# A decoder layer with 32 experts: expert weights in rooms of 4 MB, with two issuing engines

### What is the reference?

```python
def expert_mlp(x, w1, b1, w2, b2):          # x: tokens of one expert, 1024 wide
    u = x @ w1 + b1                         # w1: 1024 x 2048 (8 MB)
    x_glu = jnp.minimum(u[..., ::2], SWIGLU_LIMIT)
    x_lin = jnp.clip(u[..., 1::2], -SWIGLU_LIMIT, SWIGLU_LIMIT)
    return (x_glu * jax.nn.sigmoid(SWIGLU_ALPHA * x_glu) * (x_lin + 1.0)) @ w2 + b2   # w2: 1024 x 1024 (4 MB)

# moe: each token goes to its top 4 of 32 experts, weighted by a softmax of the 4 logits
# y = h + sum over the 4 of gate * expert_mlp(rmsnorm(h), w1[e], b1[e], w2[e], b2[e])
```

### Which lines change?

The ring is used as five rooms of 4 MB. A w1 is two loads of 4 MB and a w2 is one, each with a run of 32 KB for each partition; the first rooms' loads, and the last w2, still come in halves, and half a w1 is handed over to TensorE only with its whole room, except for the first rooms. To keep runs of 32 KB contiguous, a partition holds eight successive rows of w2, so the hidden units are spread over partitions in another order: `up` now picks its columns in fours out of every sixteen, and b1 is loaded in that order with short runs instead of being transposed on TensorE; VectorE rearranges it in four copies. ScalarE issues w2 of all experts but the first and the last, each when the first half of the w1 of the same expert has been used; the sync engine issues all else.

```diff
-PLACE_ORDER = [18, 0, 2, 12, 6, 4, 14, 16, 8, 10]
+ROOM_ORDER = [0, 12, 16, 4, 8]
 for _p in range(EXPERTS // 2):
-    CHUNKS += [("w1", 2 * _p, k) for k in range(4)]
+    CHUNKS += [("w1", 2 * _p, h) for h in range(2)]
     if _p:
-        CHUNKS += [("w2", 2 * _p - 1, j) for j in range(2)]
-    CHUNKS += [("w1", 2 * _p + 1, k) for k in range(4)] + [("w2", 2 * _p, j) for j in range(2)]
-CHUNKS += [("w2", EXPERTS - 1, j) for j in range(2)]
+        CHUNKS += [("w2", 2 * _p - 1, 0)]
+    CHUNKS += [("w1", 2 * _p + 1, h) for h in range(2)] + [("w2", 2 * _p, 0)]
+CHUNKS += [("w2", EXPERTS - 1, 0)]
+def halved(i):
+    return i <= ROOMS or i == len(CHUNKS) - 1
...
+        w1h = w1.rearrange("l e (h p k) c -> (l e) h p (k c)", h=2, p=P)
+        w2e = w2.rearrange("l e (p k) c -> (l e) p (k c)", p=P)
...
             def load_chunk(i):
-                kind, e, k = CHUNKS[i]
-                m = PLACE_ORDER[i % PLACES]
-                room = ring[:, m:m + 2, :].rearrange("p a b -> p (a b)")
+                kind, e, h = CHUNKS[i]
+                sp.dma_start(room(i), w1h[e, h]).then_inc(chunk_in[i % ROOMS][0], 16)
...
-            for i in range(PLACES, len(CHUNKS)):
-                await_used(i - PLACES)
-                load_chunk(i)
+            for i in range(ROOMS, len(CHUNKS)):
+                if CHUNKS[i][0] == "w2" and CHUNKS[i][1] < EXPERTS - 1:
+                    continue
+                if halved(i):
+                    for half in range(2):
+                        await_used(i - ROOMS, half)
+                        load_half(i, half)
+                else:
+                    await_used(i - ROOMS, 1)
+                    load_chunk(i)
...
-            for g in range(4):
-                pool.dma_start(sig_flat[32 * g:32 * g + 32, :], b1[0, :, 512 * g:512 * g + 512]).then_inc(b1_in, 16)
...
+            for g in range(4):
+                pool.dma_start(sig_flat.rearrange("p (e x) -> p e x", e=EXPERTS)[:, 8 * g:8 * g + 8, :],
+                               b1[0, 8 * g:8 * g + 8, :].rearrange("e (p x) -> p e x", p=P)).then_inc(b1_in, 16)
...
--            def b1_to_columns():
--                pe.wait_ge(b1_in, 64)
--                take(N_USES, n_freed, "b1")
--                for gl in range(2):
--                    for k in range(4):
--                        mm = pe.matmul(ps[64 * gl:64 * gl + 64, NB, P * k:P * k + P],
--                                       sig_flat[:, 2 * k + gl:2 * k + gl + 505:8], ident, start=True, stop=True)
--                mm.then_inc(n_ready, 1)
...
+                    columns = ring[:, slot, :].rearrange("p (j q x) -> p q j x", q=4, x=4)
                     for q in range(4):
-                        o, i = 64 * (q % 2), q // 2
-                        columns = ring[:, slot, 1024 * i:1024 * i + 1024].rearrange("p (j a x) -> p a j x", a=2, x=4)
-                        mm = pe.matmul(ps[o:o + 64, i, :].rearrange("p (j x) -> p j x", x=4),
-                                       xeT[:, k, SLOTS * which:SLOTS * (which + 1)], columns[:, q % 2],
+                        o = 64 * (q % 2)
+                        mm = pe.matmul(ps[o:o + 64, q // 2, :].rearrange("p (j x) -> p j x", x=4),
+                                       xeT[:, k, SLOTS * which:SLOTS * (which + 1)], columns[:, q],
                                        start=(k == 0), stop=(k == KD - 1))
...
+            def load_w2(n):
+                i = CHUNK_AT["w2", n, 0]
+                kind, e, h = CHUNKS[i - ROOMS]
+                act.wait_ge(w1_used, KD * e + 4 * h + 4)
+                m = ROOM_ORDER[i % ROOMS]
+                act.dma_start(ring[:, m:m + 4, :].rearrange("p a b -> p (a b)"), w2e[n]
+                              ).then_inc(chunk_in[i % ROOMS][0], 16)
...
             def body(p, first=False, main=False):
+                if main and p:
+                    load_w2(2 * p)
                 copy_u(2 * p, first=first and main)
...
                 gate_sigmoid(2 * p, first=first and main)
+                if main:
+                    load_w2(2 * p + 1)
                 copy_u(2 * p + 1)
...
+            dve.wait_ge(b1_in, 64)
+            raw_b1 = sig_flat.rearrange("p (e h a r g) -> p h g e r a", e=EXPERTS, h=2, a=2, r=2)
+            for h in range(2):
+                for gl in range(2):
+                    dve.tensor_copy(b1T[:, :, gl, 4 * h:4 * h + 4].rearrange("p e (r a) -> p e r a", r=2),
+                                    raw_b1[:, h, gl]).then_inc(b1_turned, 1)
+            dve.wait_ge(b1_turned, 4)
```

More of the change, by code:

```diff
@@ L55 @@
 FIRST_SLOT, STREAM_SLOTS = 6, 6
-PLACE_ORDER = [18, 0, 2, 12, 6, 4, 14, 16, 8, 10]
-PLACES = len(PLACE_ORDER)
+ROOM_ORDER = [0, 12, 16, 4, 8]
+ROOMS = len(ROOM_ORDER)
 TILE_ORDER = [("k", 0)] + [("va", t) for t in range(3)] + [("q", j) for j in range(4)] \
@@ L64 @@
 FIRST_RB = 16
-N_USES = ["n1_column", "vectors"] + [f"norm{j}" for j in range(5)] + ["b1", "keys"] + [f"attend{s}" for s in range(5)] \
+N_USES = ["n1_column", "vectors"] + [f"norm{j}" for j in range(5)] + ["keys"] + [f"attend{s}" for s in range(5)] \
     + [f"gkeys{t}" for t in range(3)] + [f"dv{h}" for h in range(GH)]
@@ L94 @@
 for _p in range(EXPERTS // 2):
-    CHUNKS += [("w1", 2 * _p, k) for k in range(4)]
+    CHUNKS += [("w1", 2 * _p, h) for h in range(2)]
     if _p:
-        CHUNKS += [("w2", 2 * _p - 1, j) for j in range(2)]
-    CHUNKS += [("w1", 2 * _p + 1, k) for k in range(4)] + [("w2", 2 * _p, j) for j in range(2)]
-CHUNKS += [("w2", EXPERTS - 1, j) for j in range(2)]
+        CHUNKS += [("w2", 2 * _p - 1, 0)]
+    CHUNKS += [("w1", 2 * _p + 1, h) for h in range(2)] + [("w2", 2 * _p, 0)]
+CHUNKS += [("w2", EXPERTS - 1, 0)]
 CHUNK_AT = {c: i for i, c in enumerate(CHUNKS)}
+def halved(i):
+    return i <= ROOMS or i == len(CHUNKS) - 1
+LANDED = {}
+for _i in range(len(CHUNKS)):
+    for _h in range(2 if halved(_i) else 1):
+        LANDED[_i, _h] = 1 + max((n for (j, h), n in LANDED.items() if j % ROOMS == _i % ROOMS and h == _h), default=0)
 CONST_AT, _at = {}, 0
@@ L274, in layer @@
             "ident_in", "consts_in", "rows_in", "small_in", "cache_in"))
-        b1_in, norm1_in = sem("b1_in"), sem("norm1_in")
+        b1_in, b1_turned, norm1_in = sem("b1_in"), sem("b1_turned"), sem("norm1_in")
         unit_in = [sem(f"unit_in{m}") for m in range(STREAM_SLOTS)]
@@ L302, in layer @@
         stores, count_ready, slots_moved = sem("stores"), sem("count_ready"), sem("slots_moved")
-        chunk_in = [sem(f"chunk_in{m}") for m in range(PLACES)]
+        chunk_in = [[sem(f"chunk_in{m}{h}") for h in range(2)] for m in range(ROOMS)]
         w1_in = [sem(f"w1_in{k}") for k in range(KD)]
@@ L327, in layer @@
         w1v = w1.rearrange("l e (h p a b) c -> (l e) h a p (b c)", h=2, p=P, a=2, b=2)
+        w1h = w1.rearrange("l e (h p k) c -> (l e) h p (k c)", h=2, p=P)
         w1r = w1.rearrange("l e (h p k) c -> (l e) h k p c", h=2, p=P)
-        w2v = w2.rearrange("l e (i p k) c -> (l e) i p (k c)", i=2, p=P)
-        w2r = w2.rearrange("l e (i p a b) c -> (l e) i a p (b c)", i=2, a=2, b=2, p=P)
-        w2_end = w2[0, EXPERTS - 1].rearrange("(i p k) (c m) -> c i p k m", i=2, p=P, m=512)
+        w2e = w2.rearrange("l e (p k) c -> (l e) p (k c)", p=P)
+        w2v = w2.rearrange("l e (p i k) c -> (l e) i p (k c)", i=2, p=P)
+        w2r = w2.rearrange("l e (p j b) c -> (l e) j p (b c)", b=2, p=P)
+        w2_end = w2[0, EXPERTS - 1].rearrange("(p i k) (c m) -> c i p k m", i=2, p=P, m=512)
         def x_tile(t):
@@ L383, in _, with room, load_half @@
                              ).then_inc(x_again[2], 16)
+            def room(i, half=None):
+                m = ROOM_ORDER[i % ROOMS]
+                slots = (m, m + 4) if half is None else (m + 2 * half, m + 2 * half + 2)
+                return ring[:, slots[0]:slots[1], :].rearrange("p a b -> p (a b)")
             def load_chunk(i):
-                kind, e, k = CHUNKS[i]
-                m = PLACE_ORDER[i % PLACES]
-                room = ring[:, m:m + 2, :].rearrange("p a b -> p (a b)")
+                kind, e, h = CHUNKS[i]
+                sp.dma_start(room(i), w1h[e, h]).then_inc(chunk_in[i % ROOMS][0], 16)
+            def load_half(i, half):
+                kind, e, h = CHUNKS[i]
                 if kind == "w1":
-                    sp.dma_start(room, w1v[e, k // 2, k % 2]).then_inc(chunk_in[i % PLACES], 16)
+                    sp.dma_start(room(i, half), w1v[e, h, half]).then_inc(chunk_in[i % ROOMS][half], 16)
                 elif e < EXPERTS - 1:
-                    sp.dma_start(room, w2v[e, k]).then_inc(chunk_in[i % PLACES], 16)
+                    sp.dma_start(room(i, half), w2v[e, half]).then_inc(chunk_in[i % ROOMS][half], 16)
                 else:
-                    load_end(m, k)
+                    load_end(ROOM_ORDER[i % ROOMS] + 2 * half, half)
             def load_end(m, c):
@@ L399, in load_end, with await_used @@
                                  ).then_inc(w2_last[2 * c + i], 16)
-            def await_used(i):
```

(53 more changed lines are left out.)

### Where does the old version spend its time?

One profiled execution on the slowest core, in us unless ns is written; L12 is line 12 of the kernel. 1 busy time (PEld: TensorE's weight loads), 2 busy tenths in 40 slices (PEclk: granted clock), 3 DMA queues, 4 the chain that ended last, 5 costly groups with the idle time before them and its releaser, 6 DMA issues.

```text
span 1221.2 us, 12735 instructions
## 1 busy us (share of the span) xinstructions
PE 1177.9 (96%) x5455; PEld 531.9 (44%) x5455; DVE 330.4 (27%) x672; ACT 185.8 (15%) x339; POOL 26.8 (2%) x53
## 2 busy tenths in 40 slices
PE   7999999999999999999999999999999999999997
PEld 6676678744333433333333333333333333333333
DVE  2505423624222222222122222222221212121222
ACT  2115321103111111101011111101010101010111
POOL 4201000000000000000000000000000000000000
PEclk9999999999999999999999999999999999999999
DMA  9743152974999999999999999999999999999995
GB/s 284 226 126 123 35 138 68 403 299 142 393 413 431 427 427 427 428 427 426 429 428 428 427 427 428 428 426 428 428 428 428 428 428 427 427 427 428 427 427 213
DMA packets 54635, 439.94 MB, mean 360 GB/s; under 512 B 4654, under 2 KB 22416, under 8 KB 30240
## 3 DMA queue, kind: packets, MB, share of 16 engines
q1 hardware_dynamic: 52448, 434.20, 86.3%
q0 software_dynamic: 1888, 4.10, 1.1%
q10 hardware_dynamic: 240, 0.79, 0.2%
HBM read 436.38 MB, written 3.67 MB: 360 GB/s over the span
## 4 chain that ended last, share of the span: by engine, by line
PE 74%; DMA 23%; ACT 1%; DVE 1%; issue 1%; ACTq 0%; DVEq 0%
PE ps L1034 25%; DMA ring<-in_w 22%; PE ps L1090 14%; PE ps L628 9%; PE ps L1107 5%; PE ps L830 3%; PE ps L926 3%; PE ps L850 2%; PE ps L618 1%; PE ps L1049 1%; PE ps L595 1%; PE ps L928 1%; PE ps L747 1%; PE ps L1012 1%; PE ps L854 1%
## 5 line engine op out<-in xcount | busy, mean ns | idle before, releaser
L1034 PE MATMUL ps<-ring,hnT 128*64 128x512 f32 x2048 | 449.3, 594 | 12.7 <-DMA ring<-in_w 12.0
L1034 PEld LDWEIGHTS ps<-ring,hnT 128*64 128x64 f32 x2048 | 147.5, 137 | 299.9 <-issue 271.7
L1090 PE MATMUL ps<-ring,xnT 128*64 128x512 f32 x992 | 219.8, 593 | 7.4 <-DMA ring<-in_w 7.4
L1913 DVE TENSOR_TENSOR xnT<-ps,b1T 128x512 f32<-128x512 f32 x32 | 22.1, 692 | 430.1 <-PE ps L1049 430.1
L1090 PEld LDWEIGHTS ps<-ring,xnT 128*64 128x64 f32 x992 | 71.6, 137 | 149.5 <-issue 133.8
L628 PE MATMUL ps<-xnT,ring 128*128 128x320 f32 x400 | 115.4, 444 | 1.1 <-DVE xnT L1539 1.1
L1426 ACT COPY hnT<-ps 128x1024 f32<-128x1024 f32 x32 | 32.4, 1012 | 477.2 <-PE ps L1034 477.2
L1934 DVE TENSOR_TENSOR acc<-acc,ps 128x1024 f32<-128x1024 f32 x32 | 39.0, 1218 | 218.0 <-PE ps L1107 218.0
L628 PEld LDWEIGHTS ps<-xnT,ring 128*128 128x128 f32 x400 | 75.9, 194 | 34.2 <-issue 3.4
L1107 PE MATMUL ps<-xnT,cst 128*128 128x512 f32 (+3 forms) x192 | 79.3, 617 | 2.7 <-ACT xnT L1439 1.3
L926 PE MATMUL ps<-region,cst 128*128 128x512 f32 x128 | 59.7, 607 | 0.7 <-issue 0.7
(11 more groups left out here) (277 smaller groups left out, 732.1 us busy)
## 6 DMA issues: line engine op xcount, KB each, us to landing
ring<-in_w SPq DMA_DIRECT2D x190, 2048.0 KB, 36.9
ring<-in_w_in SPq DMA_DIRECT2D x17, 1024.0 KB, 7.9
ring<-in_w_o SPq DMA_DIRECT2D x2, 2048.0 KB, 14.1
ring<-in_w SPq DMA_DIRECT2D x4, 1024.0 KB, 35.0
ring<-in_w_a SPq DMA_DIRECT2D x2, 1024.0 KB, 10.1
ring<-in_w_b SPq DMA_DIRECT2D x1, 2048.0 KB, 14.2
acc<-in_x_prompt SPq DMA_DIRECT2D x3, 512.0 KB, 12.6
out<-ring POOLq DMA_DIRECT2D x1, 1024.0 KB, 7.2
```

What stands on the lines that cost most here:

```text
L1034: mm = pe.matmul(ps[o:o + 64, i, :].rearrange("p (j x) -> p j x", x=4), xeT[:, k, SLOTS * which:SLOTS * (which + 1)], columns[:, q % 2], s ...
L1090: mm = pe.matmul(ps[64 * c:64 * c + 64, 6, :], hT[:, which, order_of(f), :], ring[:, slot, D * (f % 2) + 512 * c:D * (f % 2) + 512 * c + 512],
L1913: dve.tensor_tensor(glu, ps[:, 2, :].rearrange("p (f t) -> p f t", f=KF), wide(b1T[:, bass.ds(e, 1), 0, :].rearrange("p a f -> p (a f)").u ...
```

### What were the times without the change?

| what | value |
|---|---|
| profiled execution, its own time | 1223.35 us |
| its span | 1221.2 us, 12735 instructions |
| TensorE (PE) busy | 1177.9 us (96%) |
| VectorE, ScalarE busy | 330.4 us, 185.8 us |
| sync engine's DMA queue (q1) | 434.20 MB, 86.3% of 16 engines |
| chain that ended last | PE 74%, DMA 23% |
| weight loads of 2 MB | x190, 36.9 us from issue to landing |
| `up` matmuls (L1034) | x2048, idle before them 12.7 us, 12.0 of it for the weights' DMA |
| `down` matmuls (L1090) | x992, idle before them 7.4 us, all for the weights' DMA |
| transposes of 128x128 (L1049) | x256, mean 296 ns |

### What was expected?

The experts' weights were taken to bound the kernel from about 315 us, with the last byte's date and the work behind it setting the end. Terms -2 - 9 + 4 + 7 summed to zero: 1218 us, range 1203 to 1232 us.

### Did it help?

Change in run time: +0.8%.

The changed kernel takes 1229.65 us (median of 6 runs, 1227.06 to 1231.83) against 1218.43 us before (median of 6): a ratio of 1.008, 95% interval 1.006 to 1.0101. It is slower by 11 us. The profiled executions are single ones, 5 us longer than the median for the kernel before and 2 us for the changed one.

The account below looks back on a forecast made before the run.

Parts of the forecast that it names:

- the tail: At expert 31, only 4 MB follow its w1 instead of 8 MB; work trails the last byte by about 7 us more.
- The rate: Experts' weight transfers from 305 us on: runs twice as long raise the mean from 428 to about 432.5 GB/s, 9 us less.
- strongest way to slower: Experts' weight transfers: rate stays at 428 GB/s, engines limit it, lead and tail lost for nothing, about 1228 us; slower 0.37.
- The lead: Start of the experts: a room comes free only after 4 MB, so the DMA engines idle 4 us more.
- The b1 term: Ahead of the experts: eight b1 transposes of about 0.3 us leave TensorE, 2 us earlier.

### Why was the prediction wrong?

The forecast was no change, 1218 us, as the sum of four terms: 2 us won by loading b1 without transposes, 9 us won by a faster rate, 4 us lost while the ring refills in larger pieces, and 7 us lost in the tail, the work behind the last byte. The kernel took 1229.65 us.

The main cause is that w2, on a queue of its own, arrives ahead of the w1 that TensorE needs first. In the changed kernel the w2 of expert 28 was issued 14.6 us behind the w1 of TensorE's last wait, landed 2.7 us ahead of it and was first used 15.5 us after it landed. With w2 alone put back on the sync engine's queue in the order of use, everything else of the change kept, the kernel took 1218.53 us, 11.1 us less and the same as before the change. With one queue and each w2 issued one place ahead of its turn it took 1238.29 us: about 8 us of that loss are 3.5 MB of w2 ahead of its turn, and about 11 us are idle DMA engines at the start, which that order brings too. So the order of arrival is the cause; the second queue costs time by changing it.

*The failed step is the tail.* The prediction took the date of the last byte, and the work behind it, to set the end, and put 7 us of loss there, at expert 31, because w2 of expert 30 would come early. That premise did not hold even in the kernel before: TensorE's last wait for weights ended at 1128.65 us, the last weights came in at about 1206 us, and nothing waited for them. That w2 would come early was foreseen; where it costs was not. It happens to w2 after w2, and it bites at the last wait that TensorE still has, for w1 of expert 29. In the changed kernel this wait ends at 1130.47 us, when some 68 us of transfers are still to run. From there TensorE is the limit, and early w2 is worth nothing. With w2 back on the sync engine's queue the same wait ends at 1123.93 us. Counted from the first `up` of each execution (the first multiplication by w1, at 297.96 and 300.00 us, before ScalarE has issued any w2), it ends 8.6 us later with two queues, 832.5 against 823.9 us. The order accounts for it: 27.5 instead of 31.2 MB were left to move, so 3.7 MB of w2 had gone ahead, 8.6 us at 431 GB/s.

*A term was missing: TensorE's clock behind a wait.* In the changed kernel the 32 matmuls behind the last wait took 9.99 us; with w2 back on the sync engine's queue the same 32 took 7.09 us. That is 2.9 us more. With the 8.6 us of the landing and 0.4 us in the work behind, this makes up the difference of the two profiled executions from the first `up` to the end, 11.8 us (931.6 and 919.8 us); the medians differ by 11.1 us. The size of this term is partly luck: with one queue a wait of 1.99 us was followed by 32 matmuls in 7.09 us here and in 8.78 us at 947.54 us. Of the nine waits before the last in the changed kernel four were followed by slow matmuls too; as the DMA engines stay busy, each should only shorten the wait behind it, which is argued and not tested.

*A second term was missing: the larger hand-over.* With 4 MB pieces 32 matmuls stand behind the last wait instead of 16, 7.09 us instead of 3.65 us at full clock, 3.4 us. The prediction counted larger rooms only as a later refill. No run changes the hand-over alone: this term is read from the traces.

*The rate was right in kind, too large in size.* Predicted: 432.5 instead of 428 GB/s, 9 us. Measured: 431 GB/s, 0.7% of the 825 us from the first `up` to the last wait, about 6 us. With one queue, loads of 4 MB in runs of 32 KB have 431 too, and loads of 2 MB in runs of 16 KB have 428, so the rate comes with the larger loads; whether the run or the size of the load does it, no run separates. The prediction's strongest way to slower, about 1228 us from a rate that stays at 428, was not the way it went; that its time lies near the measured one is luck.

*The lead was right.* Predicted: 4 us lost while the ring refills in larger pieces. Measured: in the 68 us from the first `up`, with one queue, loads of 4 MB brought 25.2 MB and loads of 2 MB 26.7 MB; the 1.5 MB are 3.5 us. The changed kernel brought 25.3 MB, so the second queue did not change this.

*The b1 term did not show.* Predicted: 2 us earlier. With one queue and loads of 2 MB, which leaves only the new layout and the b1 path of the change, the kernel took 1217.62 us against 1217.82 us for the kernel before, within the noise (ratio 0.998 to 1.0005).

The sum from the runs, from that last kernel to the changed one: order 10.2 us (31.9 MB were left there, so 4.4 MB went ahead), lead +3.3, rate -6, hand-over +3.4, clock +2.9, together 13.8 us. From the first `up` to the end the profiled executions differ by 13.7 us (931.6 and 917.9), the medians by 12.0 us. The one gain of the change that shows, some 6 us of rate, is used up by the larger pieces; the second queue then costs 11 us.

The Trainium skill, "DMA: Bandwidth & Descriptors", section "Issuing engines are not separate DMA queues", says that transfers started by several engines run on the same sixteen DMA engines and interleave, and that only the time to issue is saved. The traces agree: 431 GB/s with either number of queues, and one issue occupies the sync engine for 0.33 us, which nothing here waits for.

### What carries over to other kernels?

When transfers are the limit and the consumer reads in a fixed order, one queue in the order of use is itself a scheduling tool: a second queue takes bandwidth from whatever is needed next, and its early data is worth nothing. Look for the last wait of the limiting engine, not for the last byte: what happens behind that wait (how much work one landing releases, at which clock) is the tail, and bytes that land afterwards are free. Longer runs can be had without a second queue, but larger pieces give their gain back in later refills and in more work behind each landing.

### What did the runs show of the hardware?

TensorE's clock fell behind short waits. Windows of the changed kernel around its last wait (PEclk is the third column from the end):

```profile
1127.13:1130.47 3.34, 0.00 (x1) 0.00 (x1) 0.00 (x0) 0.00 (x0) 0.00 (x0) 0.86 0.93 402
1130.47:1133.00 2.53, 2.53 (x6) 0.77 (x8) 0.00 (x0) 0.00 (x0) 0.00 (x0) 0.50 1.02 440
1133.00:1136.50 3.50, 3.50 (x12) 1.01 (x10) 0.00 (x0) 0.00 (x0) 0.00 (x0) 0.52 1.00 431
1136.50:1140.46 3.96, 3.96 (x21) 1.13 (x17) 0.00 (x0) 0.00 (x0) 0.00 (x0) 1.00 1.06 455
```

After 3.34 us without work the clock is at 0.50, which is 1.2 GHz, for about 6 us, and then back at 1.00, 2.4 GHz. It isn't the length of the wait alone that decides: waits of 2.82 and 2.81 us in the changed kernel were followed by 32 matmuls in 8.78 and in 7.09 us.

Two queues share the engines, but not by a fixed rule that these runs show: 4 MB on ScalarE's queue took 24.2 us (173 GB/s of the 431) beside w1 in loads of 4 MB and runs of 32 KB, and 19.2 us (218 GB/s) beside w1 in loads of 2 MB and runs of 16 KB. The Trainium skill, "DMA: Bandwidth & Descriptors", section "Queues, rings and completion order", says that each engine takes turns between the queues that have work, a packet at a time; that a w2 issued 14.6 us behind a w1 load landed at 1127.7 us, and that w1 at 1130.4 us, agrees with that.
